# Two supertiles of weight copies instead of three, a weight ring of five slots, bias rows by matmul, and a last supertile in two token halves

### What is the reference?

```python
h = rms_norm(x, g_mixer)
q, k, v, ret_gate, su, sv, sgu_gate, merge_ret, merge_sgu = split(h @ w_in)
q, k = rotary(q), rotary(k)
ret = unit_norm(retention(q, k, v)) * silu(ret_gate)            # chunks of 128, state carried on
v_n = unit_norm(gelu(sv))
sgu = gelu(su) * (tril(sgu_ws) @ v_n + sgu_bs) * silu(sgu_gate) # chunks of 128 positions
merged = sigmoid(merge_ret) * (ret @ w_ret_out) + sigmoid(merge_sgu) * (sgu @ w_sgu_out)
x = x + merged @ w_out
x = x + sigmoid(rms_norm(x, g_ple) @ w_ple_gate) * (p @ w_ple_proj)
out = rms_norm(x, g_final)
```

### Which lines change?

- COPY_AT: 14 blocks are copied in supertile 0 and 10 in supertile 1 (before 8, 8 and 8 in supertiles 0, 1 and 2). So 34 blocks come in as float32 instead of 48, and supertile 2 has none.
- The ring has five slots.
- DMA_TURNS 2: the DMA transposes begin one supertile earlier.
- In supertiles 0 and 1 the bias is added by one more matmul of a 128x128 tile of ones against a bias tile `brow` (512 columns), and no rows are swapped; from supertile 2 on it is as before.
- ZF is 4 columns instead of 512 and is broadcast; the k table drops its third part (minus sine) and one multiply takes the sign; p has one buffer instead of two.
- The last supertile's gate stage, squares, root, scaling and store run in two halves of 256 tokens, so in twice as many instructions of half the width.

```diff
-NRING = 4
+NRING = 5
-COPY_AT = [2, 2, 1, 1, 0, 0, 0, 0, 2, 2, 2, 2, 1, 1, 1, 1, 0, 0, 0, 0, 2, 2, 1, 1]
+COPY_AT = [1, 1, 1, 1, 0, 0, 0, 0, 0, 0, 0, 0, 1, 1, 1, 1, 0, 0, 0, 0, 1, 1, 0, 0]
-C_DT, C_XI, C_ZF, C_END = 0, 512, 1024, 1536
+C_DT, C_XI, C_ZF, C_END = 0, 512, 1024, 1028
-T_K, T_COS, T_SIN, T_END = 0, 768, 1280, 1792
+T_K, T_COS, T_SIN, T_END = 0, 512, 1024, 1536
-DMA_TURNS = 3
+DMA_TURNS = 2
+BIAS_ROWS = 2
-        PT = sb("pT", [128, 2, 1024], BF16)
+        PT = sb("pT", [128, 1, 1024], BF16)
...
                 if s == 0:
-                    h.wait_ge(bias_in, 32)
-                h.wait_ge(ones_in, 16 * (s + 1))
+                    h.wait_ge(const_dve, 8)
+                if s < BIAS_ROWS:
+                    h.wait_ge(svn_done, 4 * s + 4)
+                else:
+                    h.wait_ge(bias_in, 16)
+                    h.wait_ge(ones_in, 16 * (s - BIAS_ROWS + 1))
                 for dt in range(8):
                     g = dt // 2
                     o = claim("mix", s, dt)
+                    if s < BIAS_ROWS:
+                        h.matmul(v3(o, 4, 128), lhsT=ones[:], rhs=brow[:, chunk(g)].unsqueeze(1).to_broadcast([128, 4, 128]),
+                                 start=True, stop=False)
+                        for c in range(NCH):
+                            ins = h.matmul(o[:, chunk(c)], lhsT=vbuf[:, c, chunk(dt)], rhs=wsT[:, chunk(g)], start=False,
+                                           stop=(c == NCH - 1))
+                        done(ins, "mix", s, dt)
+                        continue
...
-            for m in range(8):
-                e_st(nst - 1, m)
-            mean_square("f", nst - 1)
+            for th in range(2):
+                for m in range(8):
+                    last_gate(th, m)
+                    if th == 1 and m == 4:
+                        last_mean(0)
+            last_mean(1)
...
+            for th in range(2):
+                for m in range(8):
+                    last_evict(th, m)
+                    if m >= 1:
+                        last_sq(th, m - 1)
+                if th == 1:
+                    last_root(0)
+                last_sq(th, 7)
+            last_root(1)
...
-                nsin = t4[:, 2, c, :].unsqueeze(1).to_broadcast([128, 4, 64])
-                h.tensor_tensor(out=tbv[:, :, 0, :], in0=xv[:, :, 1, :], in1=nsin, op=ALU.mult)
+                h.scalar_tensor_tensor(out=tbv[:, :, 0, :], in0=xv[:, :, 1, :], scalar=-1.0, in1=psin, op0=ALU.mult, op1=ALU.mult)
...
-                    h.tensor_tensor(out=kz[:, c, :], in0=hp_k(c), in1=ZFm, op=ALU.mult).then_inc(kz_done, 1)
+                    h.tensor_tensor(out=v3(kz[:, c, :], 4, 128), in0=v3(hp_k(c), 4, 128), in1=ZFm.unsqueeze(2).to_broadcast([128, 4, 128]),
+                                    op=ALU.mult).then_inc(kz_done, 1)
...
-                if s == 0:
-                    h.wait_ge(const_dve, 6)
-                    h.dma_start(out=wsT[126:127, :], in_=hi2).then_inc(bias_in, 16)
-                    h.dma_start(out=wsT[127:128, :], in_=lo2).then_inc(bias_in, 16)
+                if s == BIAS_ROWS:
+                    h.wait_ge(*full("mix", s - 1, 7))
+                    h.dma_start(out=wsT[126:128, :], in_=brow[0:2, :]).then_inc(bias_in, 16)
                 turn(s, B_SV + 1)
-                for c in range(NCH):
-                    h.wait_ge(svn_done, 4 * s + c + 1)
-                    h.dma_start(out=v8[2 * c:2 * c + 2, :], in_=vbuf[126:128, c, :]).then_inc(v8_in, 16)
-                h.wait_ge(v8_in, 64 * (s + 1))
-                h.dma_start(out=vbuf[126:128, :, :], in_=one2[:].unsqueeze(1).to_broadcast([2, 4, 1024])).then_inc(ones_in, 16)
+                if s >= BIAS_ROWS:
+                    for c in range(NCH):
+                        h.wait_ge(svn_done, 4 * s + c + 1)
+                        h.dma_start(out=v8[2 * c:2 * c + 2, :], in_=vbuf[126:128, c, :]).then_inc(v8_in, 16)
+                    h.wait_ge(v8_in, 64 * (s - BIAS_ROWS + 1))
+                    h.dma_start(out=vbuf[126:128].rearrange("p c (a b) -> p (c a) b", a=8, b=128),
+                                in_=ones[0:2, :].unsqueeze(1).to_broadcast([2, 32, 128])).then_inc(ones_in, 16)
...
+            for j in range(0, 4, 2):
+                h.wait_ge(xo_done, last_add(1, 2 * j + 1))
+                h.dma_start(out=out_d[nst - 1, :, 2 * j:2 * j + 2, tok(1)], in_=Xr[:, 2 * j:2 * j + 2, tok(1)]).then_inc(last_half[j], 16)
```

More of the change, by code:

```diff
@@ L125, in psum_groups @@
     take(("nd", nst - 1))
-    for m in range(8):
-        take(("eg", nst - 1, m))
-        take(("ep", nst - 1, m))
-    take(("nf", nst - 1))
+    for th in range(2):
+        for m in range(8):
+            take(("lg", th, m))
+            take(("lp", th, m))
+            if th == 1 and m == 4:
+                take(("nl", 0))
+    take(("nl", 1))
     return out
@@ L188, in build_program @@
     ident_d = nc.dram_tensor("ident", [128, 128], F32, kind="ExternalInput").ap()
-    bs2_d = nc.dram_tensor("bs2", [1, 512], F32, kind="ExternalInput").ap()
+    bs2_d = nc.dram_tensor("bs2", [2, 512], F32, kind="ExternalInput").ap()
     out_d = nc.dram_tensor("out", [NST, 128, 8, 512], F32, kind="ExternalOutput").ap()
@@ L211, in build_program @@
         w8 = sb("w8", [128, 32], BF16)
-        one2 = sb("one2", [2, 1024], BF16)
+        ones = sb("ones", [128, 128], BF16)
+        brow = sb("brow", [128, 512], BF16)
         eps = sb("eps", [128, 1], F32)
@@ L258, in build_program @@
         rt_in = sems("rt_in", 3)
-        last_even, last_odd = sems("last_even", 4), sems("last_odd", 4)
-        p_in = sems("p_in", 2)
+        first_half, last_half = sems("first_half", 4), sems("last_half", 4)
+        p_in = sem("p_in")
         cs_in = sem("cs_in")
@@ L332, in norm, with last_norm, tok, last_add @@
             return 3 * s + (2 if kind == "d" else 3) - (0 if s + 1 < nst else 1)
+        def last_norm(th):
+            return 3 * (nst - 1) + 2 + th
+        def tok(th):
+            return slice(256 * th, 256 * th + 256)
+        def last_add(th, m):
+            return 8 * (nst - 1 + th) + m + 1
         def added(q, m):
@@ L350, in build_program @@
         ZFm = cpk[:, C_ZF:C_END]
-        bs2, hi2f, lo2f, hi2, lo2 = F2[0:1, 0, :], F2[0:1, 1, :], F2[0:1, 2, :], Bp[0:1, 0, :], Bp[0:1, 1, :]
+        bs2, hi2f, lo2f, hi2, lo2 = F2[0:2, 0, :], F2[0:2, 1, :], F2[0:2, 2, :], retT[0:2, 0, :], retT[0:2, 1, :]
         wsp = sigl[:].rearrange("p a b -> p (a b)").bitcast(F32)
@@ L507, in e_st @@
                 if m == 0:
-                    h.wait_ge(p_in[s % 2], 16 * (s // 2 + 1))
+                    h.wait_ge(p_in, 16 * (s + 1))
                     if s == 0:
@@ L511, in e_st @@
                 o = claim("ep", s, m)
-                pt = v3(PT[:, s % 2], 2, 512)
+                pt = v3(PT[:, 0], 2, 512)
                 for k2 in range(2):
@@ L515, in e_st, with last_gate, last_mean @@
                 done(ins, "ep", s, m)
+            def last_gate(th, m):
+                s = nst - 1
+                h1 = hTv(s)
+                b = B_PG + m // 4
+                w = blk(s, b)
+                if th == 0 and m % 4 == 0:
+                    h.wait_ge(*slot_in(s, b))
+                o = claim("lg", th, m)
+                for kt in range(8):
+                    if th == 0 and m == 0:
+                        h.wait_ge(h1_done, 8 * s + kt + 1)
+                    ins = h.matmul(o[:, 0:256], lhsT=w[:, kt, chunk(m % 4)], rhs=h1[:, kt, tok(th)], start=(kt == 0), stop=(kt == 7))
+                done(ins, "lg", th, m)
+                if th == 0 and m == 0:
+                    h.wait_ge(p_in, 16 * (s + 1))
+                o = claim("lp", th, m)
+                pt = v3(PT[:, 0], 2, 512)
+                for k2 in range(2):
+                    ins = h.matmul(o[:, 0:256], lhsT=wpp[:, k2, chunk(m)], rhs=pt[:, k2, tok(th)], start=(k2 == 0), stop=(k2 == 1))
+                done(ins, "lp", th, m)
+            def last_mean(th):
+                q = last_norm(th)
+                o = claim("nl", th)
+                h.wait_ge(acc_done, added(q, 7))
+                done(h.matmul(o[:, 0:256], lhsT=mean[:], rhs=ACC[:, last_norm(0) % 2, tok(th)], start=True, stop=True), "nl", th)
             h.wait_ge(const_pool, 3)
@@ L663, in _ @@
                 a_sq(0, m)
-            h.wait_ge(const_pool, 4)
+            h.wait_ge(const_pool, 5)
             root("a", 0)
@@ L722, in _, with last_evict, last_sq, last_root @@
             root("d", nst - 1)
[L723 to L728, removed]
+            def last_evict(th, m):
+                k, _ = U[("lg", th, m)]
+                if m >= 4:
+                    h.wait_ge(xadd_done, last_add(th, m) - 4)
+                h.wait_ge(*full("lg", th, m))
+                h.activation(out=F2[:, m % 4, tok(th)], in_=bank[k][:, 0:256], func=AF.Sigmoid).then_inc(bank_evac[k], 1)
+            def last_sq(th, m):
+                n = 8 * last_norm(th) + m
```

(108 more changed lines are left out.)

### What did one profiled run look like?

One profiled execution on the slowest core, in us unless ns is written; L12 is line 12 of the kernel. 1 busy time (PEld: TensorE's weight loads), 2 busy tenths in 40 slices (PEclk: granted clock), 3 DMA queues, 4 the chain that ended last, 5 costly groups with the idle time before them and its releaser, 6 DMA issues.

```text
span 2993.8 us, 47192 instructions; the slowest of 8 cores (2971.9 to 2993.8 us)
## 1 busy us (share of the span) xinstructions
PE 2900.0 (97%) x14540; PEld 1377.9 (46%) x14540; DVE 1900.3 (63%) x3990; ACT 1092.3 (36%) x1677; POOL 436.5 (15%) x441
## 2 busy tenths in 40 slices
PE   8799899999999999999999999999999999999995
PEld 3344444445444454444445444444444445444442
DVE  5456645667576675766667576676757667576654
ACT  2324333344342433424244342433424244342422
POOL 2112112021020201102021110201102020110201
PEclk9999999999999999999999999999999999999997
DMA  9998987758476474846648375574846647475461
GB/s 186 185 193 184 236 192 182 232 189 249 154 215 188 154 236 153 250 150 196 204 147 253 142 226 176 182 216 145 254 156 197 202 157 240 144 241 159 149 198 70
DMA packets 153026, 567.60 MB, mean 190 GB/s; under 512 B 79185, under 2 KB 79185, under 8 KB 92882
## 3 DMA queue, kind: packets, MB, share of 16 engines
q1 hardware_dynamic: 138642, 477.00, 49.7%
q0 software_dynamic: 14144, 87.60, 14.4%
HBM read 543.34 MB, written 58.72 MB: 201 GB/s over the span
## 4 chain that ended last, share of the span: by engine, by line
PE 88%; DMA 8%; DVE 2%; issue 1%; ACT 0%; SPq 0%; POOL 0%; DVEq 0%; ACTq 0%; POOLq 0%
PE bank L396 38%; PE bank L386 23%; PE bank L505 7%; PE bank L421 6%; PE bank L492 5%; DMA ring<-wall 3%; DMA Fp<-xt 2%; PE bank L514 2%; PE bank L479 2%; DMA wsc<-ring 1%; DMA v<-vbuf 1%; PE bank L446 1%; PE bank L447 1%; PE bank L556 1%; PE bank L455 1%
## 5 line engine op out<-in xcount | busy, mean ns | idle before, releaser
L396 PE MATMUL bank<-hT,ring 128*128 128x512 bf16 x3584 | 792.5, 380 | 13.8 <-DMA ring<-wall 8.8
L386 PE MATMUL bank<-ring,hT 128*128 128x512 bf16 x3584 | 793.6, 381 | 1.3 <-DMA ring<-wall 1.3
L396 PEld LDWEIGHTS bank<-hT,ring 128*128 128x128 bf16 x3584 | 349.7, 98 | 427.2 <-issue 22.0
L386 PEld LDWEIGHTS bank<-ring,hT 128*128 128x128 bf16 x3584 | 350.4, 98 | 423.6 <-issue 11.9
L608 ACT ACTIVATE SQ<-Xr 128x512 bf16<-128x512 f32 x256 | 160.7, 630 | 590.1 <-DVE Xr L951 506.7
L1076 POOL TENSOR_TENSOR Xr<-Xr,F 128x512 f32<-128x512 f32 x128 | 165.2, 1295 | 976.8 <-DVE F L773 976.8
L505 PE MATMUL bank<-hT,ring 128*128 128x512 bf16 x1024 | 245.6, 382 | 6.0 <-DVE hT L760 4.4
L396 PE MATMUL bank<-gu,ring 128*128 128x512 bf16 x1024 | 236.7, 379 | 0.0
L396 PE MATMUL bank<-retT,ring 128*128 128x512 bf16 x1024 | 234.1, 379 | 0.0
L421 PE MATMUL bank<-hT,ring 128*128 128x512 bf16 x1024 | 226.9, 379 | 2.8 <-DMA ring<-wall 2.0
L773 DVE TENSOR_TENSOR F<-bank,F 128x512 f32<-128x512 f32 x128 | 88.5, 692 | 208.7 <-ACT F L641 208.7
(11 more groups left out here) (98 smaller groups left out, 3290.9 us busy)
## 6 DMA issues: line engine op xcount, KB each, us to landing
ring<-wsc SPq DMA_DIRECT2D x336, 1024.0 KB, 6.0
ring<-wall POOLq DMA_DIRECT2D x48, 1024.0 KB, 17.7
Fp<-xt SPq DMA_DIRECT2D x64, 512.0 KB, 6.1
out<-Xr POOLq DMA_DIRECT2D x30, 1024.0 KB, 9.5
Xr<-xt SPq DMA_DIRECT2D x30, 1024.0 KB, 9.2
wsc<-ring SPq DMA_DIRECT2D x24, 1024.0 KB, 15.4
cs<-cstab SPq DMA_DIRECT2D x16, 896.0 KB, 6.9
pT<-pt POOLq DMA_DIRECT2D x16, 256.0 KB, 13.9
```

What stands on the lines that cost most here:

```text
L386: ins = h.matmul(o, lhsT=hv[:, kt, chunk(c)], rhs=w[:, kt, :], start=(kt == 0), stop=(kt == 7))
L396: ins = h.matmul(o, lhsT=w[:, kt, chunk(m)], rhs=src[:, kt, :], start=(kt == 0), stop=(kt == 7))
```

### How fast was the old version?

| | before |
|---|---|
| median of 3 runs | 2995.56 us (2994.04 to 2995.56) |
| profiled execution | 2995.33 us |
| span of its slowest core (core 3) | 2993.8 us |
| spans of the 8 cores | 2971.9 to 2993.8 us |
| TensorE busy | 2900.0 us, 97% |
| VectorE / ScalarE / GpSimd busy | 63% / 36% / 15% |
| DMA | 567.60 MB, mean 190 GB/s |
| `ring<-wall` | 48 of 1 MB written, 17.7 us to landing |
| `ring<-wsc` | 336 of 1 MB, 6.0 us to landing |
| `wsc<-ring` | 24 of 1 MB, 15.4 us to landing |

### What was predicted before the run?

The prediction took TensorE as saturated from 564 us to the last supertile, leaving gains only in early idle stretches and the tail: -12 -8 -6 +6 -6 = -26, from 2995.6 to about 2969 us, range 2948 to 2989.

### Faster or slower?

Change in run time: -0.17%.

| | before | changed |
|---|---|---|
| median | 2995.56 us | 2990.36 us |
| ratio of the two | | 0.9983, 95% interval 0.9976 to 0.9991 |
| profiled execution, span of its slowest core | 2995.33 us, 2993.8 us | 2988.66 us, 2987.1 us |
| spans of the 8 cores | 2971.9 to 2993.8 us | 2983.1 to 2987.1 us |
| median of the 8 spans | 2985.9 us | 2986.2 us |

The kernel is faster by 5 us, 0.17%, where 26 us were forecast; the forecast had given such a small change (within 0.2%) a chance of 0.07. The median core did not get faster at all; only the slowest ones did.

A forecast was written before the change was run, and what follows sets the result against it.

The forecast's parts named there:

- From 564 us on TensorE is saturated up to the last supertile: Steady supertiles: no effect there; the change acts only in three early idle stretches (22.8, 15.8, 11.7 us) and the 25 us tail.
- The early part: Before 564 us: fewer row swaps -12, sum-of-squares waits -8, supertile 2 and fifth slot -6, extra early copies +6 us.
- The bias without the row swap: Early supertiles: two of three TensorE stalls (20.8 us in all) go, at eight wide matmuls each; -12 us.
- the forecast's own counter-case: Start bound by DMA bandwidth alone: 27 us paid in supertile 0, swap gain becomes ring wait; about 3004 us; slower 0.06.
- The sum of squares: Early waits of 15.0 us, from x loads late behind the row swap in SyncE's queue and under weight loads; -8 us.
- a lump of -6: Supertile 2 without float32 loads, copies and one transpose set, fifth slot, ring waits of 8.8 us, possible clock rise; -6 us.
- The plan of the copies: Supertile 0: about four more copies, plus one block for the fifth slot; five megabytes, 27 us, partly hidden; +6 us.
- The end: Tail behind the last gate matmul: half-width pieces shorten the 13 us chain, the 11 us after it partly shared; -6 us.

### Why was the prediction wrong?

The forecast was 2969 us (2948 to 2989), 26 us faster. The measured time was 2990.36 us, 5 us faster, ratio 0.9983 (0.9976 to 0.9991).

**The main cause: a side effect on the PSUM banks that the forecast had no term for.** Starting the DMA transposes one supertile earlier takes five tiles out of the counter that deals out PSUM banks. From supertile 2 on, in every supertile, the first chunk of the retention takes over the bank of the rg tile that TensorE has just finished, and TensorE waits 0.9 us for ScalarE to evict it. The pitch of a supertile, from its start to the next one's, rises from 178.57 to 179.68 us, and the part from supertile 3 to the last w_out takes 14.6 us more. Both directions were run. The kernel before with that renumbering alone took 1.0047 of its time (1.0029 to 1.0064) with a pitch of 179.66 us. The changed kernel with the counter set five places on took 2971.49 us, 0.9930 (0.9913 to 0.9947), with a pitch of 178.59 us. By the ratio that is 21 us under the kernel before, so this one effect holds some 16 of the 21 us that the forecast was off. The Trainium skill, page "PSUM — Partial Sum Buffer", section "PSUM bank collisions raise a hardware error", says that semaphores are to guard access to PSUM by bank (and quadrant of the partitions) and not by address. The kernel guards by bank, and the trace shows that wait, 0.93 us behind the eviction; with another bank for the tile it is gone.

**The step that failed: "From 564 us on TensorE is saturated up to the last supertile, so the change acts only where it idles."** It is true of what a change can gain there: nothing. It is not true of what it can lose. Between 564 and 2840 us TensorE was busy 2275.45 of 2276 us in the kernel before, and 2264.61 after. The added wait is paid in each of 14 supertiles.

**The early part, -12 -8 -6 +6 = -20 us, came out in its sum by luck, not term by term.** The slowest core reached supertile 3 20.6 us earlier (618.4 to 597.8), the median core 13.1 (610.2 to 597.1).

- The bias without the row swap, -12 us, was the largest term and is worth nothing: with the row swap put back alone the time was 2990.35 us, 0.9977 (0.9966 to 0.9987). In supertile 0 the DMA is the limit; its share was 1.02 and 206 GB/s between 40 and 230 us. A wait of 23.1 us came back there, none in the next two supertiles, and the next supertile still started within 1 us of where it did. This was the mechanism of the forecast's own counter-case, the gain by the swap turning into a wait for the ring, and it came true.
- The sum of squares, -8 us, was put down to loads of x that come late behind the row swap. Its wait went in supertiles 1 and 2, but in supertile 0 it grew from 3.9 to 13.2 us, with loads of x that landed in 21.7 instead of 12.7 us. The swap was not the cause: with the swap put back alone the wait stayed away in supertiles 1 and 2 and fell to 5.5 us in supertile 0, where the loads landed in 9.7 us.
- The fifth slot was one part of a lump of -6 and is the largest gain that a run shows. With four slots and the rest as changed the kernel took 3002.48 us, 1.0012 (1.0000 to 1.0023), which is 0.29%, 9 us, above the changed one, and reached supertile 3 at 607.3 instead of 597.1 us, with its cores 17.5 us apart there instead of 4.4.
- The plan of the copies: its price in supertile 0 was put at +6; supertile 1 starts 10.1 us later than before. Its gain in supertile 2 is real, 14.6 us, most of it one wait for the rows of ones, which meet the copies there with the old plan (13.5 us on its slowest core). But with the old plan put back supertile 1 was 8.5 us shorter (184.6 against 193.1), supertile 3 started at 590.5 us, and the time was 0.9988 (0.9962 to 1.0013). So no net gain of the plan is shown; the cores are 4.4 us apart at supertile 3 instead of 9.1.
- Taken as if they added up, the fifth slot (10.2 us), the plan (a loss of 2 to 7) and the swap (0.6 or less) leave some 4 to 9 of the median core's 13.1 us, by this estimate, to parts that were not run alone: the DMA transposes one supertile earlier, the smaller tables and the single buffer for p. That stays open.

**The end, -6 us forecast, -0.7 us measured.** With the old end put back, the part from the last w_out to the end took 64.2 us instead of 63.1 to 63.7. Three parts explain the size, read from the traces of before and after; no run takes them one by one. The gate stage got some 2 us longer (21.2 to 23.4 us from its first to its last matmul, median of the cores). While the pieces of h come one by one, in 5 us, the kernel before gets the eight matmuls of a whole tile done and the changed one those of half a tile; the eight of the other half take 1.71 us more at a granted clock of 0.50, the 1.2 GHz level, or 0.87 at 1.00. The rest goes, as far as the traces tell, with the clock, which came back 8.5 to 10.2 us after the first gate matmul instead of 6.4 to 8.8. That this is a price of the halves is not shown: with the halves kept and only the bank numbering put back the clock came back after 7.2 to 8.6 us, and the gate stage took 22.5 us. The chain from the last gate matmul to the last store's issue got shorter, but only from 13.3 to 11.7 us, since the root of the first half comes after the gates of the second half on ScalarE (2967.78 us, 2.9 us behind the last gate matmul at 2964.9), so that its scaling starts at 2970.17 and all 16 pieces run as one row of 6.6 us, where 8 wide ones took 5.4. And behind the last issue 10.5 us remain of 11.8: the stores land in 2.6 to 3.3 us, so most of that is not the output's transfer, and I had counted on sharing it.

The median of the eight spans was 2985.9 us before and is 2986.2 us after. What is left of the gain is that the slowest cores came up to the others.

### What carries over to other kernels?

When a change adds or drops a tile in a rotation of buffers, list for the steady loop which tile each buffer held before and how long ago it was released, and compare that list before and after; here such a list, which the numbering code alone gives, names the tile that cost 14.6 us. A saturated engine is safe from gain, not from loss. In a stretch where the DMA is at its limit, waits are named after whoever comes last and move from one name to the next: take the start of the next stage as the measure, not the sum of a wait. Here a longer lead for the DMA (the fifth slot) brought 10 us at the start of supertile 3, while fewer bytes later, bought with more bytes first, brought none that a run shows.

### What did the runs show of the hardware?

- The clock in the last gate stage takes the levels 0.50 and 1.00 in stretches of 2 us, and a value between them (0.80, 0.81) only in the stretch that holds the change. The Trainium skill, page "TensorE: Matmul & The Clock Gate", section "What's actually happening", says that the gate knows two levels only and that values between them are no level of their own; the rows agree.
- With the DMA busy nearly all the time (share 0.97 to the start of supertile 1 before, 1.00 after), the changed kernel issued 13 copies instead of 8 and 27 float32 blocks instead of 26 in the first 225 us. A block took 25.6 us to land instead of 18.0, a copy 25.4 instead of 18.4, a load of x 21.7 instead of 12.7, while the total rate went only from 188 to 200 GB/s.
- On two engines an operation of half the width took more than half the time: VectorE's final scaling takes 0.40 us for 256 tokens (6.02 us for 15) and 0.67 for 512 (5.39 for 8), GpSimd's addition 0.73 against 1.31.
